# Layer 0 as one block with one order of work: the projections of one pair of heads stand between the attention steps of another pair

**Profiler page.** The page is one execution under the profiler, slowest core; times in us unless marked ns, Lnnn a source line. Parts: engine busy times, 40 slices in busy tenths (PEclk is TensorE's granted clock), DMA queues, the critical chain, the costliest instruction groups (busy, mean ns, idle before and its releaser), DMA issues. The chain is left out here.

```text
span 3274.8 us, 29533 instructions; the slowest of 8 cores (3234.3 to 3274.8 us)
## 1 busy us (share of the span) xinstructions
PE 2109.9 (64%) x8832; PEld 863.7 (26%) x8832; DVE 1306.4 (40%) x2610; ACT 905.6 (28%) x1745; POOL 287.0 (9%) x263
## 2 busy tenths in 40 slices
PE   4983599628962898501198665488626876547974
PEld 2431122213420232101143222233213332223421
DVE  4724300227263001166301788633311058874231
ACT  5221455234213454100431111123224211112331
POOL 0000000220000001310000000010220010002013
PEclk9996589868985699755599555599867975558987
DMA  6212000362201001400510300000353120000014
GB/s 165 31 22 28 1 1 1 129 187 73 39 1 27 1 1 65 141 22 0 135 26 13 46 0 1 0 1 1 129 154 77 26 45 0 1 1 0 1 65 148
DMA packets 69913, 147.59 MB, mean 45 GB/s; under 512 B 8560, under 2 KB 43632, under 8 KB 69248
## 3 DMA queue, kind: packets, MB, share of 16 engines
q1 hardware_dynamic: 33408, 110.61, 10.4%
q0 software_dynamic: 36352, 35.10, 7.3%
HBM read 147.23 MB, written 33.55 MB: 55 GB/s over the span
## 5 line engine op out<-in xcount | busy, mean ns | idle before, releaser
L408 PE MATMUL psf<-hT,wb 128*128 128x512 bf16 x1280 | 308.2, 395 | 2.5 <-ACT hT L198 2.5
L951 PE MATMUL psf<-hT,wb 128*128 128x512 bf16 x1280 | 286.8, 388 | 22.1 <-DMA wb<-o_w_in 19.3
L220 PE MATMUL psb<-identb,hb 128*128 128x128 bf16 x512 | 64.7, 306 | 271.3 <-DVE hb L211 247.1
L1208 PE MATMUL psf<-gpad,diag 128*128 128x512 bf16 x992 | 220.9, 384 | 16.5 <-DVE diag L1271 16.5
L628 ACT ACTIVATE PT<-psf 128x512 bf16<-128x512 f32 (+1 forms) x320 | 167.7, 531 | 177.0 <-PE psf L574 105.9
L306 POOL TENSOR_TENSOR tmF<-tmF,xr 128x1024 f32<-128x1024 f32 x64 | 149.9, 2343 | 647.4 <-DVE tmF L296 356.6
L1038 PE MATMUL psf<-suT,wv_sb 32*128 32x256 bf16 x512 | 200.5, 623 | 2.4 <-PEq L926 2.4
L296 DVE SCALAR_TENSOR_TENSOR tmF<-psf,stF,gtF 128x512 f32<-128x512 f32 x128 | 90.2, 746 | 266.4 <-DMA out<-tmF 265.5
L1059 PE MATMUL psf<-w_sb,Sp 128*128 128x256 bf16 x128 | 38.6, 405 | 225.2 <-ACT Sp L1115 225.2
L951 PEld LDWEIGHTS psf<-hT,wb 128*128 128x128 bf16 x1280 | 127.3, 100 | 181.1 <-issue 36.7
L408 PEld LDWEIGHTS psf<-hT,wb 128*128 128x128 bf16 x1280 | 128.5, 101 | 159.8 <-issue 22.4
(11 more groups left out here) (245 smaller groups left out, 3172.9 us busy)
## 6 DMA issues: line engine op xcount, KB each, us to landing
out<-tmF SPq DMA_DIRECT2D x64, 512.0 KB, 2.9
xb<-x SPq DMA_DIRECT2D x32, 512.0 KB, 7.5
xr<-x SPq DMA_DIRECT2D x32, 512.0 KB, 4.3
xb<-out SPq DMA_DIRECT2D x32, 512.0 KB, 3.9
xr<-out SPq DMA_DIRECT2D x32, 512.0 KB, 4.2
wb<-e_w_in POOLq DMA_DIRECT2D x12, 1024.0 KB, 10.8
wb<-o_w_in POOLq DMA_DIRECT2D x10, 1024.0 KB, 9.7
wo<-e_w_out POOLq DMA_DIRECT2D x4, 1024.0 KB, 12.4
```

What stands on the lines that cost most here:

```text
L220: ins = e.transpose(out=psb[:, k * 128:(k + 1) * 128], in_=self.hb[tt % 2][:, k * 128:(k + 1) * 128], identity=identb[:])
L408: ins = e.matmul(bk[:], lhsT=w[:, k, m * 128:(m + 1) * 128], rhs=hT[:, k, c * 512:(c + 1) * 512], start=(k == 0), stop=(k == 7))
L951: ins = e.matmul(psf[n % 3][:], lhsT=w[:, k, m * 128:(m + 1) * 128], rhs=hT[:, k, c * 512:(c + 1) * 512], start=(k == 0), stop=(k == 7))
L1208: ins = e.matmul(psf[ct % 2][:], lhsT=diag[ct][:, k, :], rhs=gpad[:, ct, 2 + c * 512 + k:2 + c * 512 + k + 512], start=(k == 0), stop=(k = ...
```

**Old kernel.**

| | us |
|---|---|
| time before, median of 2 runs | 3321.64 (3310.37 and 3332.9) |
| the profiled execution's own time | 3276.67 |
| its span on the slowest core | 3274.8 |
| TensorE busy | 2109.9 (64%) |
| VectorE busy | 1306.4 (40%) |
| ScalarE busy | 905.6 (28%) |
| GpSimd busy | 287.0 (9%) |

**Reference program.**

```python
def moba_attention(q, k, v):             # 4 heads of 128, blocks of 256 keys
    kbar = mean of k over each block
    gate = q . kbar, over the blocks before q's own, -inf elsewhere
    _, idx = lax.top_k(gate, 3)          # 3 earlier blocks for each query
    s_sel = scores of q with the keys of those 3 blocks; s_own = with its own block, causal
    p = softmax(concat(s_sel, s_own)); return p @ v

def even_mixer(h, w_in, pool_w, pool_scale, w_out):
    z = h @ w_in                         # 1024 -> 3072
    q, k, v, ga, pu, gb = jnp.split(z, [A, 2*A, 3*A, 4*A, 4*A + POOL_WIDTH], axis=-1)
    q = rope_partial(q); k = rope_partial(k)          # 32 of 128 dimensions of a head
    att = moba_attention(q, k, v).reshape(b, s, A) * jax.nn.silu(ga)
    pool = multiscale_pool(pu, pool_w, pool_scale) * jax.nn.silu(gb)   # windows 2, 4, 8, 16
    return jnp.concatenate([att, pool], axis=-1) @ w_out

def reference(x, ...):
    for i in range(DEPTH):
        y = (even_mixer, odd_mixer)[i % 2](rms_norm(x, pre_norm_g[i]), ...)
        x = x + rms_norm(y, post_norm_g[i])
```

**Change tried.** The three blocks of layer 0 and the loop over images become one block. A list, `SCHED`, holds every piece of work of layer 0 in one order, and each of the five engines walks the same list and does its part of each item. A unit u is a pair of heads of an image (0 and 1 for the first image, 2 and 3 for the second). Unit 0's projections come first; then the 40 attention steps of unit u, now for two heads at once, take the projection tiles of unit u + 1 between scores and values; the last attention takes the first image's output projection, and the second image's comes last. The tiles that are not scores, values or sums rotate through three PSUM banks (`pR`). Only one pair of score banks (`pS`) is left, and scores of a step wait for the exponentials of the step before. Values and sums are matmuls of 64 output columns with a `tile_position`, the masks are matmuls of 8 rows with one, and masks are added only for queries from 1024 on. Rotation acts on the 32 rotated dimensions of q and k of both heads together, four DMAs per tile bring the dimensions into place, the softmax's bound comes from the norms as a bias of `Exp` instead of a row of the mask, SiLU becomes `Tanh` with half the argument, the window sums, squares and the last products of attention move to GpSimd, and the branches' outputs pass through DRAM (`mix`). The lists of layer 1 stay as they are.

```diff
@@ constants and lists @@
+STEPS = [(qc, kt) for qc in range(4) for kt in range(4 * qc + 4)]
+NS = len(STEPS)
...
+def proj_items(u, normed):
+    b = u // 2
+    lead = []
+    if normed:
+        lead = [("nrm", b, 0), ("nrm", b, 1)]
+        for tt in range(4):
+            lead.append(("tr", b, tt))
+            lead.append(("nrm", b, tt + 2))
+    chunks = []
+    for c in range(4):
+        L = [("qk", u, c, 0), ("qk", u, c, 1), ("rot", u, c)]
+        if c:
+            L += [("st", u, c - 1), ("win", u, c - 1, 1), ("pm", u, c - 1, 1)]
+        L += [("qk", u, c, 2), ("qk", u, c, 3), ("pu", u, c, 0), ("V", u, c, 0), ("V", u, c, 1), ("ga", u, c, 0), ("sq", u, c),
+              ("win", u, c, 0), ("pu", u, c, 1), ("ga", u, c, 1), ("gb", u, c, 0), ("pm", u, c, 0), ("gb", u, c, 1)]
+        if normed and c < 3:
+            at = [3, 7, 10, 14]
+            for i in (3, 2, 1, 0):
+                tt = 4 * c + 4 + i
+                ins = [("tr", b, tt)]
+                if tt + 2 < 16:
+                    ins.append(("nrm", b, tt + 2))
+                L[at[i]:at[i]] = ins
+        chunks += L
+    tail = [("st", u, 3), ("statm", u), ("win", u, 3, 1), ("pm", u, 3, 1), ("bias", u), ("kbar", u), ("gate", u), ("selT", u)]
+    return lead + chunks + tail
+
+def pe_cost(it):
+    return {"qk": 8, "V": 8, "ga": 8, "pu": 8, "gb": 8, "out": 8, "tr": 3, "rot": 1, "st": 1, "pm": 1, "gate": 4, "selT": 2}.get(it[0], 0)
+
+def attention_items(u, side):
+    total = sum(pe_cost(it) for it in side)
+    out, done, i = [], 0, 0
+    held = []
+    for n, (qc, kt) in enumerate(STEPS):
+        out.append(("S", u, n))
+        while i < len(side) and done + pe_cost(side[i]) / 2 <= total * (n + 1) / NS:
+            done += pe_cost(side[i])
+            out.append(side[i])
+            i += 1
+        out += held
+        held = []
+        out.append(("PV", u, n))
+        if kt == 4 * qc + 3:
+            held = [("rz", u, qc, 0), ("rz", u, qc, 1), ("rz", u, qc, 2), ("rz", u, qc, 3), ("ao", u, qc)]
+    out += side[i:]
+    return out + held
+
+def out_items(b):
+    L = []
+    for tt in range(16):
+        L += [("out", b, tt, 0), ("out", b, tt, 1), ("outn", b, tt)]
+        if tt:
+            L.append(("outa", b, tt - 1))
+        if tt % 4 == 3 and 4 * b + tt // 4 + 2 < 8:
+            m = 4 * b + tt // 4 + 2
+            L.append(("mixl", m // 4, m % 4))
+    L.append(("outa", b, 15))
+    return L
+
+def schedule():
+    sc = [("xl", 0), ("xl", 1), ("xl", 2), ("cs", 0)]
+    sc += proj_items(0, True)
+    sc += attention_items(0, proj_items(1, False))
+    sc += attention_items(1, proj_items(2, True))
+    sc += attention_items(2, proj_items(3, False) + [("mixl", 0, 0), ("mixl", 0, 1)])
+    sc += attention_items(3, out_items(0))
+    sc += out_items(1)
...
+SCHED = schedule()
...
+        pS = top.enter_context(nc.psum_tensor("pS", [128, 1024], F32))
+        pXY = top.enter_context(nc.psum_tensor("pXY", [128, 1024], F32))
+        pR = top.enter_context(nc.psum_tensor("pR", [128, 1536], F32))
+        pZ = top.enter_context(nc.psum_tensor("pZ", [128, 512], F32))
...
+        hT = sbt(L0, "hT", [128, 8, SEQ], BF16)
+        Wr = sbt(L0, "Wr", [128, 16 * 1024], BF16)
+        qkU = [sbt(L0, f"qkU{i}", [128, 4, SEQ], BF16) for i in range(2)]
+        Vu = [sbt(L0, f"Vu{i}", [128, 16, 256], BF16) for i in range(2)]
+        gates = [sbt(L0, f"gates{i}", [128, 2, SEQ], BF16) for i in range(2)]
...
+        PT = [sbt(L0, f"PT{i}", [128, 2, 512], BF16) for i in range(2)]
+        XYs = sbt(L0, "XYs", [128, 2, 512], F32)
+        Zs = sbt(L0, "Zs", [128, 512], F32)
...
+        def room(e, it):
+            if TURN[it]:
+                e.wait_ge(r_free[BANK[it]], TURN[it])
+
+        def made(e, it):
+            e.wait_ge(sd_mm, ORD[it])
+
+        def taken(e, it):
+            e.wait_ge(r_free[BANK[it]], TURN[it] + 1)
...
@@ block.sync @@
+                    elif k in ("qk", "rot"):
+                        u, c = it[1], it[2]
+                        if k == "qk" and it[3] == 0:
+                            continue
+                        j = 0 if k == "rot" else it[3]
+                        taken(e, it)
+                        if c == 0 and u >= 2:
+                            e.wait_ge(a_s, NS * (u - 1))
+                        for a in range(4):
+                            e.dma_start(out=qkU[u % 2][32 * j:32 * j + 32, a, c * 512:(c + 1) * 512],
+                                        in_=stg[32 * a:32 * a + 32, j, :]).then_inc(qd[j], 16)
...
@@ block.tensor @@
+                    elif k == "S":
+                        u, n = it[1:]
+                        qc, kt = STEPS[n]
+                        g = NS * u + n
+                        off = max(0, kt * 128 - qc * 512)
+                        q0, q1 = qc * 512 + off, (qc + 1) * 512
+                        own = kt >= 4 * qc
+                        masked = qc >= 2 and kt < 4 * qc + 2
+                        if n == 0:
+                            for j in range(4):
+                                e.wait_ge(qd[j], 256 * (u + 1))
+                        if masked and kt == 0 and qc == 2:
+                            taken(e, ("selT", u))
+                        if g:
+                            e.wait_ge(a_p, g)
+                        for h in range(2):
+                            ins = e.matmul(pS[:, h * 512 + off:(h + 1) * 512], lhsT=qkU[u % 2][:, 2 + h, kt * 128:(kt + 1) * 128], rhs=qkU[u % 2][:, h, q0:q1],
+                                           start=True, stop=not (own or masked))
+                        if masked:
+                            m0 = max(off, 256) if own else off
+                            for h in range(2):
+                                ins = e.matmul(pS[:, h * 512 + m0:(h + 1) * 512], lhsT=e8[32 * h:32 * h + 8, (kt // 2) * 128:(kt // 2 + 1) * 128],
+                                               rhs=Mrow[u % 2][32 * h:32 * h + 8, qc * 512 + m0 - 1024:q1 - 1024], start=False, stop=not own, tile_position=(32 * h, 0))
+                        if own:
+                            for h in range(2):
+                                ins = e.matmul(pS[:, h * 512 + off:h * 512 + off + 128], lhsT=identb[:], rhs=trineg[:], start=False, stop=True)
+                        ins.then_inc(a_s, 1)
+                    elif k == "PV":
+                        u, n = it[1:]
+                        qc, kt = STEPS[n]
+                        g = NS * u + n
+                        off = max(0, kt * 128 - qc * 512)
+                        last = kt == 4 * qc + 3
+                        if n == 0:
+                            for c in range(4):
+                                for i in range(2):
+                                    taken(e, ("V", u, c, i))
+                        e.wait_ge(a_p, g + 1)
+                        if kt == 0 and 4 * u + qc:
+                            e.wait_ge(xy_out, 4 * u + qc)
+                            e.wait_ge(z_out, 4 * u + qc)
+                        p = PT[g % 2]
+                        for x in range(2):
+                            for h in range(2):
+                                e.matmul(pXY[64 * h:64 * h + 64, x * 512 + off:(x + 1) * 512], lhsT=Vu[u % 2][:, kt, h * 128 + x * 64:h * 128 + x * 64 + 64],
+                                         rhs=p[:, h, off:512], start=(kt == 0), stop=last, tile_position=(0, 64 * h))
+                        for h in range(2):
+                            ins = e.matmul(pZ[64 * h:64 * h + 64, off:512], lhsT=onesb[:, 0:64], rhs=p[:, h, off:512], start=(kt == 0), stop=last,
+                                           tile_position=(0, 64 * h))
+                        ins.then_inc(a_pv, 1)
...
@@ block.scalar @@
+                        e.wait_ge(a_s, g + 1)
+                        if g >= 2:
+                            e.wait_ge(a_pv, g - 1)
+                        e.activation(out=PT[g % 2][:, :, off:512], in_=pS[:, :].rearrange("p (h t) -> p h t", h=2)[:, :, off:512], func=AF.Exp, scale=scale,
+                                     bias=biasb[u % 2][:, qc:qc + 1]).then_inc(a_p, 1)
...
+                        e.activation(out=tb[m % 2][:], in_=rb(it), func=AF.Tanh, scale=0.5).then_inc(t_done, 1)
...
+                            e.activation(out=XYs[:], in_=pXY[:, :].rearrange("p (x t) -> p x t", x=2), func=AF.Copy).then_inc(xy_out, 1)
...
@@ block.vector @@
+                    elif k == "rz":
+                        u, qc, i = it[1:]
+                        if i == 0:
+                            e.wait_ge(z_out, 4 * u + qc + 1)
+                        e.reciprocal(out=Zs[:, i * 128:(i + 1) * 128], in_=Zs[:, i * 128:(i + 1) * 128]).then_inc(rz_done, 1)
...
@@ block.gpsimd @@
+                        for lv in range(gg + 1):
+                            sh = 1 << lv
+                            lo = 2 * sh
+                            if lv:
+                                e.wait_ge(p_lvs, lvs)
```

(108 more changed lines are left out.)

1086 lines of the change are left out of this document (648 added, 438 removed).

**Outcome.** The edit saved 13.3% of the run time.

The kernel after takes 2849.65 us (median; 2846.18 to 2920.61) as against 3294.44 us for the kernel before, run beside it: a ratio of 0.8674, with a 95% interval of 0.8639 to 0.8709. That is 13.3% faster, or about 437 us. Some executions of either kernel run slower, with half of the cores at a lower granted clock; they are in the medians and not in the ratios, which is why the ratio is not quite the quotient of the two medians. The profiled execution took 2846.18 us, its span is 2844.6 us, and the forecast was 2,790 us.

A forecast was written before the change was run, and what follows sets the result against it. Layer 0 was taken as bound by lack of overlap between its stages; 130 + 510 + 130 + 80 gives 850 us, plus 20 for waits, 870 against 1,400, so 3,322 - 530 gives about 2,790 us, range 2,670 to 2,930.

The forecast's parts named there:

- the sum for layer 0: Layer 0 after the change: its stages plus 20 us of waits, 870 us against 1,400 before.
- the lack of overlap between its stages: Claimed bound of layer 0 before: about 1,400 us of the span, with TensorE busy for some 970.
- The stages' windows: Layer 0 before, one image: projections 150 us, attention steps 200, block selection 165, output projection 120.
- the making of the block selection: Stage of layer 0 before: TensorE busy for 70.5 of 165 us, at a granted clock of 0.59.
- Attention of one pair: Attention steps of two heads in layer 0 after: about 75 us, more if half-width matmuls do not overlap.
- Three mixed stages: Layer 0, attention with the next pair's projections: each 75 + 85 + 10 us for the changeover, 510 in all.
- The loads and the first pair: Start of layer 0 after the change, loads and first pair of heads: 130 us.
- waits among three banks: Layer 0 after the change: 20 us added to 850 for waits among three banks.
- The last attention with one output projection: Near the end of layer 0 after the change: 75 + 51 us, put at 130.
- the last output projection: End of layer 0: 80 us, about 5 us a tile with GpSimd's 2.34 us addition in the chain.
- The way to the slower side: Layer 0's 160 steps: single score buffer leaves gaps, clock falls to 0.59, about 3,400 us in all; slower given 0.02.

**Why the prediction came out as it did.**

The forecast was 2,790 us, 530 less than the 3,322 us then measured; the kernel takes 2,850, which is 437 less than the kernel before run beside it. The direction was right, and the sum for layer 0 was too low: 870 us were forecast, 968 came. That the total is off by only 60 us is in part luck. The stages were read from an execution with a span of 3,274.8 us, and the 530 us were taken from a time 47 us longer than that. From the span, the same sum gives 1,877 + 870 = 2,747 us, 98 below the 2,845 measured.

The main cause of the outcome is that layer 0 is shorter in each of its stages, and most of that does not come from the interleaving. Layer 0 takes 968 us instead of 1,398; TensorE is busy for 767 of them instead of 969, and idle for 201 instead of 429. With the four attentions standing alone, a second pair of score banks and the scores issued a step ahead, as the kernel before has them, the kernel took 2922.8 us, 0.8895 of the kernel before: 363 of some 435 us without any projection between two attention steps. Its layer 0 lasts 1,036 us. For both images together its attention steps take 248 us instead of 374, the start, the projections and the choice of blocks 606 instead of 749, and the output projections 182 instead of 275. Mixing the stages takes off the last 68 us (about 73 by the ratios), all of it idle time of TensorE, which is busy for 769 and 767 us in the two kernels.

Within those stages, one part was measured by itself: left out of both kernels, the choice of blocks takes 171 us from the one before and 48 from the one after, so about 123 us of the gain are its own. In the kernel before the choice stood alone, with TensorE busy for 35.75 of 106 us at a clock of 0.50. The rest was not taken apart. In the attention steps the half-width matmuls that run side by side, the smaller masks and a granted clock of 0.94 to 0.97 instead of 0.85 to 0.87 come together; and the barriers that are gone, the rotation of fewer dimensions, `Tanh` for SiLU and the work moved to GpSimd were not run one by one.

Interleaving decides the outcome all the same, since this kernel has a single score buffer. With the projections put behind the attentions and all else kept, the kernel takes 3278.5 us, 1.0001 of the kernel before (interval 0.9966 to 1.0036): the gain is gone, because each of the four attentions then takes 154 us at a clock of 0.50 (4.41 us a step), and TensorE waits for the `Exp` in each of the 40 steps, 52.2 us per attention. Against that order interleaving is worth 435 us, against the order with the scores ahead 73. In this change it mostly hides what the change itself brought, a single score buffer.

Point by point:

- That layer 0 was bound by the lack of overlap between its stages was right in part: TensorE's idle time fell by 228 us, but its busy time fell by 202 as well. The stages' windows were also cut in the wrong places. The projections of an image took 200 and 206 us, not 150, and the attention steps 182 and 192, not 200. What was called the making of the block selection, 165 us, was 106 us of it and the end of the projections, where TensorE waited for window sums; its removal is 123 us of the gain and not most of it.
- Attention of one pair was put at about 75 us, more if the half-width matmuls do not overlap. They overlap, and a lone attention with the scores ahead took 61 to 63 us, a third less than the 91 to 96 us per pair of before. The six half-width matmuls of a step take 0.77 us where six in a row would take 1.29, an estimate from the 0.216 us from one full matmul to the next; the order of the two heads among them changed nothing clearly (with the four value matmuls sorted by head instead of by half the kernel took 0.8719 of the kernel before as against 0.8674, with overlapping intervals). The Trainium skill ("TensorEngine Tiling (Array Packing)", Key Properties) states that different tiles can load weights and multiply in parallel; the trace agrees, with 0.77 us. The same section says that a change of the tiling mode drains the engine. The trace fits that, though no run isolates it. A full step with masks changes the mode three times, and its 1.63 us are 0.33 more than six passes of 0.216 us (two of scores, one of masks, two of values, one of sums), about 0.1 us a change if the changes are all of the difference, which is an estimate.
- Three mixed stages of 170 us were forecast. They took 177, 197 and 178 us, 42 us more in all.
- The loads and the first pair were given 130 us. This is the term that was mis-sized most: 188 us. TensorE first works at 29.5 us (18.9 us in the kernel before), since VectorE waits 26.1 us for the last of five small constants before it scales the first tile of x. Later TensorE waits for the window sums in each chunk of 512 tokens, and the clock is 0.90 over the whole stretch. How the other 47 of the 58 us divide was not measured.
- 20 us were allowed for waits among three banks. The banks cost next to nothing (7.8 us before 1,280 projection matmuls). The largest waits were those of the list's order, which the sum had left out: the matmul of the pooling branch stood in the list before its window sum (the running sum over 2 to 16 tokens) could be ready, and TensorE waited 71.3 us for it. With the two pooling matmuls of a chunk placed later in the list, the kernel took 0.8461 of the kernel before, some 70 us less, and layer 0 ended at 902 us. That is two thirds of the 98 us by which layer 0 missed the forecast.
- The last attention with one output projection was put at 130 us and took 136, the last output projection at 80 and took 92.
- The way to the slower side, a gap in every step with the clock down, was described with about 3,400 us as its end. It did not come, because about 2 us of projections per step cover the 1.11 us of `Exp` (TensorE waited for it 13.1 us in all); but the order without mixing shows that the mechanism is real: 3278.5 us.

**What to carry to other kernels.**

A chain of score, exponential and value must be covered by something: the next step's scores with a second buffer, or foreign work between them. Here either was enough to keep most of the gain: foreign work was 73 us better than the lookahead, and having neither cost 435. Both together were not tried. Before a foreign stage is woven in, price the plain lookahead, because the buffer that the foreign tiles take may be the one that would have done most of the job.

In one fixed order for all engines, place each consumer by the time when its input is ready on the slowest engine, not by the place where it is written in the algorithm: moving two small matmuls of a chunk by a few tiles was worth 70 us. Count the start separately, since the first stage has nothing to hide behind.

**What the runs showed of the hardware.**

The granted clock does not always rise when TensorE becomes busy. In the kernel before, TensorE was busy without a gap in the first 40 us of the attention steps on core 3, yet it had 0.51, while core 1 had 0.97 in the same stretch of the same execution:

```profile
390.00:430.00 40.00, 37.86 (x163) 12.35 (x163) 2.53 (x4) 22.72 (x44) 3.46 (x3) 0.97 0.00 1
...
390.00:430.00 40.00, 40.00 (x103) 9.40 (x101) 2.07 (x3) 15.26 (x29) 3.46 (x3) 0.51 0.00 1
```

In the kernel before without the choice of blocks, the slowest core (core 0, span 3119.9 us) went through the first 97 us of its attention steps at 0.53, busy for 91.73 of them, where core 1 was back at 1.00 after 22 us. So a stage that begins after an idle stretch can cost a different time on each core, and the slowest core sets the result. The spans of the eight cores lay within 41 us in the kernel before (3234.3 to 3274.8) and within 14 us in the kernel after, which has fewer such stretches in layer 0; that the one comes from the other was not shown. What decides how early a core's clock rises was not tried.
